# Unread matrix products placed in four of TensorE's waits, in a two-part decoder trunk on eight cores

**Trace summary.** One profiled execution on the slowest core, in us unless ns is written; L12 is line 12 of the kernel. 1 busy time (PEld: TensorE's weight loads), 2 busy tenths in 40 slices (PEclk: granted clock), 3 DMA queues, 4 the chain that ended last, 5 costly groups with the idle time before them and its releaser, 6 DMA issues.

```text
span 332.5 us, 3968 instructions; the slowest of 8 cores (327.8 to 332.5 us)
## 1 busy us (share of the span) xinstructions
PE 304.5 (92%) x1352; PEld 143.6 (43%) x1352; DVE 125.0 (38%) x209; ACT 112.0 (34%) x160; POOL 21.8 (7%) x23
## 2 busy tenths in 40 slices
PE   0999799999999999969998899979998999999992
PEld 0554353626265646332333335756542333344331
DVE  2779866754647558666211213120112000000003
ACT  2621468582758373569020212220202200002000
POOL 0089600000000000000000000000000000000000
PEclk9999989999999999996888688888886888888888
DMA  6999999999999999999999999999999999999301
GB/s 165 311 353 339 345 347 336 351 313 328 320 353 341 345 342 346 335 350 322 332 324 343 351 340 343 347 344 312 324 331 338 320 319 350 340 343 338 139 0 32
DMA packets 16531, 103.52 MB, mean 311 GB/s; under 512 B 1888, under 2 KB 2400, under 8 KB 5760
## 3 DMA queue, kind: packets, MB, share of 16 engines
q1 hardware_dynamic: 15856, 101.40, 90.5%
q0 software_dynamic: 288, 1.57, 1.3%
q10 hardware_dynamic: 368, 0.30, 0.3%
HBM read 103.00 MB, written 0.26 MB: 311 GB/s over the span
## 4 chain that ended last, share of the span: by engine, by line
PE 78%; DVE 8%; DMA 4%; issue 4%; ACT 3%; SPq 1%; DVEq 0%; ACTq 0%
PE ps L438 43%; PE ps L537 11%; PE ps L452 5%; DMA ring<-weights 4%; PE ps L549 3%; PE ps L707 3%; PE ps L678 3%; PE ps L693 3%; PE ps L483 2%; PE ps L464 2%; DVE v L1054 1%; DVE soft L1008 1%; PE ps L470 1%; SPq L366 1%; PE ps L478 1%
## 5 line engine op out<-in xcount | busy, mean ns | idle before, releaser
L438 PE MATMUL ps<-ring,x_t 128*64 128x512 f32 (+1 forms) x192 | 48.9, 678 | 0.6 <-DVE x_t L1187 0.6
L438 PE MATMUL ps<-ring,x_near 128*64 128x512 f32 x176 | 41.5, 601 | 0.0
L438 PEld LDWEIGHTS ps<-ring,x_t 128*64 128x64 f32 x192 | 16.9, 163 | 30.4 <-issue 30.4
L438 PEld LDWEIGHTS ps<-ring,x_near 128*64 128x64 f32 x176 | 11.2, 136 | 26.2 <-issue 26.2
L1054 DVE SCALAR_TENSOR_TENSOR v<-zl,par,v 128x512 f32<-128x512 f32 x24 | 20.7, 861 | 3.1 <-ACT v L812 1.5
L537 PE MATMUL ps<-x_h,w_h 128*128 128x512 f32 x64 | 18.4, 423 | 2.9 <-DVE w_l L980 2.9
L1231 DVE TENSOR_TENSOR hid<-ps,silu 128x512 f32<-128x512 f32 (+1 forms) x3 | 1.9, 647 | 46.9 <-PE ps L438 46.9
L771 ACT ACTIVATE w_h<-ring 128x1024 fp32r<-128x1024 f32 x8 | 8.5, 1061 | 30.7 <-PE ps L537 17.0
L1163 DVE BATCH_NORM_STATS2 stats<-ps 128x6 f32<-128x512 f32 x3 | 2.1, 699 | 42.5 <-PE ps L761 24.1
L537 PE MATMUL ps<-x_l,w_h 128*128 128x512 f32 x64 | 17.5, 410 | 0.0
L537 PE MATMUL ps<-x_h,w_l 128*128 128x512 f32 x64 | 16.7, 396 | 0.0
(11 more groups left out here) (198 smaller groups left out, 409.2 us busy)
## 6 DMA issues: line engine op xcount, KB each, us to landing
ring<-weights SPq DMA_DIRECT2D x69, 1024.0 KB, 19.4
late_ring<-weights SPq DMA_DIRECT2D x12, 1024.0 KB, 10.8
ring<-weights SPq DMA_DIRECT2D x8, 768.0 KB, 7.6
ring<-weights SPq DMA_DIRECT2D x9, 512.0 KB, 21.9
early_ring<-weights SPq DMA_DIRECT2D x2, 1024.0 KB, 27.0
x_raw<-x_window SPq DMA_DIRECT2D x4, 416.0 KB, 9.7
mem<-mem_rows POOLq DMA_DIRECT2D x1, 1024.0 KB, 11.4
rate<-rate_w SPq DMA_DIRECT2D x1, 512.0 KB, 14.4
```

Source lines behind the costliest of these rows:

```text
L438: ins = nc.tensor.matmul(ps[half * T:(half + 1) * T, bank, 0:w], stationary(2 * u + k2), src[:, at:at + w], start=start and k2 == 0, stop= ...
```

**Old kernel.**

| | before |
|---|---|
| time, median of 3 runs | 335.66 us (334.34 to 336.69) |
| profiled execution, time | 334.08 us |
| its span, slowest core (core 2) | 332.5 us |
| spans of the 8 cores | 327.8 to 332.5 us |
| mean granted clock, core 2 / core 5 | 0.884 / 0.905 |
| TensorE busy | 304.5 us, 92% |
| VectorE, ScalarE, GpSimd busy | 38%, 34%, 7% |
| DMA | 103.52 MB, mean 311 GB/s |

**Task.**

```python
SEQ, D_MODEL, N_MEM, D_FF = 512, 1024, 256, 2816        # BATCH = DEPTH = 1
z = x @ w_in + b_in                                     # 8 * D_MODEL columns
y_pool = multiscale_pool(z_pool, pool_w, pool_scale)    # windows 2, 4, 8, 16, then a product per group, * pool_scale
y_lru  = rg_lru(z_lru, ...) @ lru_w_out                 # conv4, sigmoid gates r and i, scan over the sequence
y_conv = gated_short_conv(z_b, z_c, z_h, sconv_w, sconv_w_out)
merged = gates[0] * y_pool + gates[1] * y_lru + gates[2] * y_conv
x = layer_norm(ALPHA * x + merged @ w_mix_out, ...)     # norm 0
xa = memory_cross_attention(x, mem, w_q, w_k, w_v, w_o) # 4 heads, softmax over 256 memory tokens
x = layer_norm(ALPHA * x + xa, ...)                     # norm 1
ff = (silu(x @ w_gate) * (x @ w_up)) @ w_down
x = layer_norm(ALPHA * x + ff, ...)                     # norm 2
```

**Patch.** The four unread products at the start become a function, and it is called in five more places: 5 products ahead of the wait for the last `i` (the scale row), 3 at norm 0 and 1 at norm 1 behind the products that combine mean and variance, 3 behind the scores, and 2 ahead of the wait for the copy of the turned probabilities. Each writes 64 x 288 elements, from 64 stationary columns, into a bank that is overwritten later before it is read.

```diff
+            def at_work(bank, n):
+                for k in range(n):
+                    nc.tensor.matmul(ps[0:T, bank, 0:3 * (NEAR + T)], own(k), x_near[:, 0:3, :], start=True, stop=True)
...
             pe.wait_ge(near_in, 16)
-            for k in range(WARM_PRODUCTS):
-                nc.tensor.matmul(ps[0:T, WARM_BANK, 0:3 * (NEAR + T)], own(k), x_near[:, 0:3, :], start=True, stop=True)
+            at_work(WARM_BANK, WARM_PRODUCTS)
...
             residual(MIX_BANK, own)
+            at_work(MT_BANKS[0], 5)
             pe.wait_ge(i_done, KT)
             repeated(R_SCALE, SCALE_BANK).then_inc(scale_full, 1)
...
                 if n == 1:
                     repeated(R_B, GB_BANKS[1]).then_inc(gb_full, 1)
+                    at_work(turned[0], 1)
+                if n == 0:
+                    at_work(MT_BANKS[0], 3)
                 if turned is not None:
...
                 ins.then_inc(score_full, 1)
+            at_work(PM_BANKS[2], 3)
             for s2 in range(2):
                 pe.wait_ge(prob_done, s2 + 1)
...
             ins.then_inc(probt_full, 1)
 
+            at_work(PM_BANKS[2], 2)
             pe.wait_ge(probt_copied, 1)
```

**After the run.** Run time went down by 3.0%.

| | before | after |
|---|---|---|
| time, median | 336.18 us (of 4; 334.34 to 341.84) | 325.25 us (of 4; 324.72 to 326.61) |
| ratio after / before | | 0.970, 95% interval 0.962 to 0.978 |
| spans of the 8 cores, profiled execution | 327.8 to 332.5 us | 321.8 to 322.9 us |
| mean granted clock of the 8 cores | 0.884 to 0.905 | 0.937 to 0.991 |
| TensorE's waits for weights, by core | 0 on all eight | 2.9 to 14.4 us |

The kernel is 10.9 us (3.0%) faster; 4.5 us were forecast.

A forecast was written before the change was run, and what follows sets the result against it. TensorE was taken as the bound, its clock as the gain: 4 us at the scale row, 0.7 us at each norm, less 0.35 us at the softmax, makes 5 us; less half a microsecond, 331.2 us, range 327.5 to 334.8.

The forecast's parts named there:

- The gain at norm 0: At each norm, filling TensorE's wait (1.81 us at norm 0) avoids the clock's fall: 0.7 us won.
- The gain at the scale row: Filling the 2.60 us wait ahead of the scale row avoids the fall to 0.50: 4 us on every core but core 5.
- The cost at the turned probabilities: At the softmax, two unread products make 1.2 us in a wait of 0.84 us, costing about 0.35 us.
- The price of an unread product: Estimated at 0.5 us at full clock and 0.6 us at 0.81; five make 2.4 us ahead of the scale row.
- The limit set by the transfers: Transfer share near 1 throughout, last weights landing before 313 us: only about 10 us could be had at all.
- the idle time of core 5 between 156 and 158 us: Read as core 5 already idling 1.4 us for weights, a sign that the transfers cap the gain.
- The way to a slower kernel: More TensorE work brings 0.81 earlier or lowers the clock; unread products delay real ones some 1.5 us: 337.2 us. Slower by over 1%: 0.04.

**Why the prediction was right about TensorE's clock and wrong about which part of it.**

The forecast was 331.2 us, with a range of 327.5 to 334.8 us; the kernel took 325.25 us, below the range. The direction was right, and so was the place of the gain, TensorE's clock. The part of the clock that was priced was not: the forecast priced the falls to 0.50 and took the level of 0.81 behind them as given.

**The main cause.** The change keeps the granted clock from a long stay at 0.81. Before, TensorE stands idle 2.60 us ahead of the scale row, the clock falls to 0.50 (1.2 GHz), returns to 1.00 (2.4 GHz) and, on six of eight cores, goes to 0.81 some 4 to 8 us later, until about 320 us; the other two follow at norm 0. With both long waits filled it is 1.00 until norm 1 at about 230 us. What that level costs is seen inside one execution of the kernel with the scale-row call alone: all eight cores fall to 0.50 at norm 0; cores 0 to 3 then go to 0.81 and span 327.2 to 329.7 us, cores 4 to 7 return to 1.00, never show 0.81 in spite of more falls at the softmax and at norm 1, and span 319.5 to 320.3 us. Taken pair by pair (cores 0 and 1, 2 and 3, and so on, with the longer span of the two), a mean clock under 0.91 and a span of 327.8 us or more always go together. That is so for 36 of 80 pairs in 20 executions of the kernel before, 27 of 44 with the scale-row call alone, 3 of 16 with every call but that one, and 0 of 80 in all kernels that have both the call at the scale row and the one at norm 0. The slowest core counts, so one such pair sets the time. The same 20 executions of the kernel before fall in three groups: 14 took 333.1 to 336.2 us (lowest mean clock of a core 0.876 to 0.890), five 330.0 to 330.9 us (0.899 to 0.905), and one, in which no core was under 0.96, 323.0 us, with none of the added products.

**The gain at norm 0, forecast as 0.7 us, is the step that failed.** It was read as the slowing of one product in its own fall (9.37 us against 8.63 us). But 8.63 us is itself the time at 0.81; at full clock the product takes 7.09 us, as do all of its kind up to norm 1. A return from 0.81 to 1.00 stood in the sum with nothing. With the call at norm 0 added to that at the scale row the time went from 331.34 us to 323.75 us, 7.6 us. Between the products that combine mean and variance at norm 0 and at norm 1 core 2 took 67.5 us before and 57.0 us after. Core 5, on which the forecast leaned for the scale row, showed in the same trace that the 0.81 was no given: 1.00 up to norm 0, a fall to 0.50, 1.00 again for some six microseconds, and 0.81 from then on.

**The gain at the scale row, forecast as 4 us, came out in size, but not for the reason given.** The call there alone gave 331.34 us against 334.69 us, 3.4 us by the medians; the ratio of 0.9925, with an interval of 0.9861 to 0.9988, makes it 2.5 us. It was read from the span of core 5, which is 4.7 us shorter than core 2's, as the price of the fall to 0.50. Core 4 of the same trace had such a fall, 3 us long, without the 0.81 behind it, and was no slower from the scale row to norm 0 than core 5 (27.05 and 27.06 us). Core 0 had the same fall and then the 0.81 and took 30.00 us; core 2, 6.5 us at 0.50 and then the 0.81, took 31.72 us. So most of the 4 us is the level too, and that the sum met it is luck. Nor do the gains of the two calls add up in a fixed order: with every call but the one at the scale row two of four executions took 322.9 and 323.1 us and two 332.6 and 334.8 us.

**The Trainium skill on that level.** The Trainium skill's page "TensorE: Matmul & The Clock Gate", Part 1, describes a peak-current limit that takes a whole die to 13/16 of the clock, 0.81, once a third core of it runs dense products, and holds it while the load lasts. The level agrees with this trace. Its stay agrees in part: it lasts some 160 us on six cores of the kernel before, but ends at about 320 us with products still running. The rest doesn't agree: after the change all eight cores run products at 1.00 from 50 to 230 us, and after norm 1 cores 0 and 1 are at 0.81 while cores 2 and 3 of the same die are at 1.00 (means of 0.942, 0.940, 0.978 and 0.985 over the span). By the Trainium skill's page the 0.81 would be no thing that this kernel can avoid; the measurement decides.

**The cost at the turned probabilities, forecast as 0.35 us, was small and didn't matter.** The product behind that wait begins 1.04 us after the last transpose ends instead of 0.84 us, 0.2 us later. Without the calls at the softmax and at norm 1 the kernel took 323.75 us; with them, on another chip, 324.28 us. They bring nothing that was measured. The price of an unread product was about right: the five at the scale row took 2.59 us where 2.4 us had been put.

**The limit set by the transfers was right in size.** It was put at about 10 us, and the profiled span fell by 9.6 us (332.5 to 322.9 us). The last weights land at 312.04 us and TensorE ends its products 3.8 us later. With the clock held at norm 1 as well the kernel took 323.86 us, and with about 3.8 us more of unread products in the feed-forward part on top of that 324.23 us, where the changed kernel on the same chip took 324.28 us. One reading behind the forecast was wrong: the idle time of core 5 between 156 and 158 us was no wait for weights, of which no core of the kernel before has any, but 1.45 us of waiting for ScalarE's `lru_t`. After the change the same wait is there on core 2, with the same 1.45 us.

**The way to a slower kernel** was that more work would bring the 0.81 earlier. The opposite happened: more work in the waits kept it away.

**What to carry to other kernels.**

Look at TensorE's granted clock by stretches on every core before judging a wait: a wait of two microseconds can cost its own length, a few microseconds at 0.50, and then, with some probability, a fifth of the clock for as long as 160 us. When one core has an event that the others lack, follow that core to the end before using the difference of spans as the price of the event, and take the price of a product from a stretch at 1.00 and not from its neighbour at 0.81. And work out where the next limit stands: here the transfers took over after 10 us, and every further call in a wait was worth nothing. When executions of one kernel differ by several per cent, set their times beside the clocks of their cores first: here the groups of times were groups of clocks, and the change moved the share of each.

**What the runs showed of the hardware that had not been expected.**

- A steady granted clock of 0.81, beside 1.00 and 0.50, follows a return from 0.50 to 1.00 by some 4 to 8 us. It isn't certain: it followed on cores 0 to 3 and not on cores 4 to 7 of one execution, behind the same falls. On the six cores of the kernel before that had it from about 160 us, it ended at about 320 us, while TensorE was busy.
- It comes to both cores of a pair, within half a microsecond. In each execution, cores 0 and 1, 2 and 3, 4 and 5, 6 and 7 have about the same mean clock (0.900 and 0.904 beside 0.970 and 0.972), while pairs of one die can differ. What ties a pair together was not tried.
- In the eight profiled executions it began on ten pairs, each time after both cores of the pair had returned from 0.50. Sixteen other such falls of both cores, and all 14 falls of one core alone, at the scale row, a norm or the softmax, were not followed by it. Core 4 of the kernel before is such a case: it fell at the scale row, its partner core 5 didn't, and both stayed at 1.00 until they fell together at norm 0. This is a count from traces; no run was made to test it.
- A return from 0.50 at about 45 us was followed by no 0.81 in any trace, not even where both cores of a pair had one (cores 2 and 3, 4 and 5, 6 and 7 of the changed kernel). What decides it stays open.
- The level costs by where it begins. From the scale row or from norm 0 on it set the time; from norm 1 on it cost nothing at the end: after the change cores 0, 1, 6 and 7 are at 0.81 from 246 to 250 us on and span 321.8 to 322.6 us, beside 322.0 to 322.9 us for the others.
- The fall to 0.50 itself was almost free once the transfers set the end: without the scale-row call core 7 was at 0.50 from 147.5 to 154 us, never at 0.81, and had a span of 321.1 us, like cores 0, 1, 4 and 6, which did not fall there and span 320.7 to 321.3 us.
